# A decoder layer on eight cores: order of the feed-forward passes, and where weights are cast to bf16

## The edit

The passes of the first feed-forward (0) now all stand ahead of those of the second (1). The casts of the second feed-forward's 17 pieces are laid from pass 1, chunk 4, to pass 6, chunk 10, where they lay from pass 0's sixth output to pass 3, chunk 18. Pieces 0 to 5 of the first are not stored from their slots; their slots wait for no store, and the pieces are cast again, from memory to memory, at chunks 19 and 21 and in the first four outputs of pass 0. In the mixer, the transposes of a unit's attention weights (ptr) are emitted one event later, the same event as ScalarE's copy of them. The memory part (its loads, its norm and projection) starts at chunk 13 in place of 8, and some small loads and casts move back.

```diff
-PASSES = [(0, [0, 1], True), (0, [2], False), (0, [3], False), (0, [4], False), (1, [0], False), (0, [5], False),
-          (1, [1], False), (0, [6], False), (1, [2], False), (0, [7], False), (1, [3], False), (1, [4], False),
+PASSES = [(0, [0, 1], True), (0, [2], False), (0, [3], False), (0, [4], False), (0, [5], False), (0, [6], False),
+          (0, [7], False), (1, [0], False), (1, [1], False), (1, [2], False), (1, [3], False), (1, [4], False),
           (1, [5], False), (1, [6], False), (1, [7], True)]
+
+NLATE = 6
...
     for k in range(8):
-        put((0, "u", 0, 8 + k), "mem", k)
+        put((0, "u", 0, 13 + k), "mem", k)
...
-            if ph == 2 and 0 <= u - 1 < 12:
+            if ph == 3 and 0 <= u - 1 < 12:
                 ptr(t, u - 1)
...
-            if p == 0 and kind == "g" and a == 0 and b in (8, 10, 12):
-                i = (b - 8) // 2
+            if kind == "g" and a == 0 and (p, b) in ((0, 12), (1, 3), (1, 6)):
+                i = ((0, 12), (1, 3), (1, 6)).index((p, b))
                 c_in[3 + i].then_inc(act.dma_start(out=gpost[i][:], in_=g_post[i].partition_broadcast(128)), "gpost", 16)
...
                 s.wait_ge(pool, key)
-                scr_in[0][(n - NRING) % NPIECE].wait_ge(pool, "st")
+                if n - NRING >= NLATE:
+                    scr_in[0][n - NRING].wait_ge(pool, "st")
...
-        first = [n for n, pt in enumerate(PTS) if pt[0] == 0 and pt[1] == "o" and pt[2] == 5][0]
-        end = [n for n, pt in enumerate(PTS) if pt[0] == 3 and pt[1] == "g" and pt[3] == 18][0]
+        first = [n for n, pt in enumerate(PTS) if pt[0] == 1 and pt[1] == "g" and pt[3] == 4][0]
+        end = [n for n, pt in enumerate(PTS) if pt[0] == 6 and pt[1] == "g" and pt[3] == 10][0]
...
-                elif b == 9:
+                elif b == 13:
                     mkv_in.then_inc(pool.dma_start(out=wmix[:, 0:4096], in_=w_mkv), "mkv", 16)
-                elif b == 14:
+                elif b == 17:
...
-                elif b in (16, 18):
-                    k = b // 2 - 8
+                elif b in (18, 20):
+                    k = b // 2 - 9
                     mi_scr[k].then_inc(pool.dma_start(out=scr_mi[k], in_=w_mi[k]), "in", 16)
-            if p == 0 and kind == "o" and b == 0 and a in (1, 3):
-                mo_scr[a // 2].then_inc(pool.dma_start(out=scr_mo[a // 2], in_=w_mo[a // 2]), "in", 16)
+            if (p == 0 and kind == "g" and a == 0 and b in (19, 21)) or (p == 0 and kind == "o" and b == 1 and a < 4):
+                k = (b - 19) // 2 if kind == "g" else 2 + a
+                scr_in[0][k].then_inc(pool.dma_start(out=scr_ff[0][k], in_=w_ff[0][k]), "st", 16)
+            if p == 0 and kind == "o" and b == 0 and a in (5, 6):
+                mo_scr[a - 5].then_inc(pool.dma_start(out=scr_mo[a - 5], in_=w_mo[a - 5]), "in", 16)
...
                 for m in first_at.get(n, ()):
-                    keep_piece(m)
+                    if m >= NLATE:
+                        keep_piece(m)
```

## The computation

```python
x = x + 0.5 * rms_norm(swiglu(rms_norm(x, ln_ffn1_pre), w_ffn1_in, w_ffn1_out), ln_ffn1_post)
xn = rms_norm(x, ln_mix_pre)
q_swa, k_swa, v_swa, q_mem, x_rnn, g_rnn = split(xn @ w_in)
o = concat([window_attention(q_swa, k_swa, v_swa), memory_attention(q_mem, mk, mv), rg_lru(conv(x_rnn)) * gelu(g_rnn)])
x = x + rms_norm(o @ w_out, ln_mix_post)
x = x + 0.5 * rms_norm(swiglu(rms_norm(x, ln_ffn2_pre), w_ffn2_in, w_ffn2_out), ln_ffn2_post)
```

## Baseline

| | |
|---|---|
| time, median of 3 | 2620.97 us (2611.95 to 2761.49) |
| profiled execution, its time / its span | 2608.84 us / 2607.3 us |
| TensorE busy (PE) | 2432.6 us, 93% |
| VectorE / ScalarE / GpSimd busy | 1217.4 / 1016.5 / 196.5 us |
| DMA, 40 slices of 65.2 us, tenths, first ten | 9988797599 |
| granted clock, the same slices | 9899989999 |
| ring<-scr_ff, 238 loads of 1024 KB | 8.1 us to landing, median |
| ring<-w_ff, 17 casts into the ring | 15.3 us |
| scr_ff<-ring, 17 stores | 31.2 us |

### Profiler output for the unedited kernel

How to read it: one execution, slowest core, us unless ns; L and a number is a source line. 1 busy time by engine, 2 the same in 40 slices (tenths; PEclk the granted TensorE clock), 3 DMA queues, 4 the chain that set the end, 5 groups by cost and what they waited for, 6 DMA issues and landing times.

```text
span 2607.3 us, 38878 instructions; the slowest of 8 cores (2561.6 to 2607.3 us)
## 1 busy us (share of the span) xinstructions
PE 2432.6 (93%) x13150; PEld 1118.3 (43%) x13150; DVE 1217.4 (47%) x2129; ACT 1016.5 (39%) x2161; POOL 196.5 (8%) x476
## 2 busy tenths in 40 slices
PE   5799969999989999989978999999999999999998
PEld 2344434444434444444434444444444444444443
DVE  3333233654455365536433456435645653654342
ACT  4121123553354264436422347425534633642111
POOL 2010000001001000100110100100010010000000
PEclk9899989999999999999989999999999999999999
DMA  9988797599775645735598564653665547457531
GB/s 187 232 164 196 178 275 225 130 275 242 136 260 179 225 178 193 253 112 202 202 221 251 180 229 151 227 196 135 242 226 193 181 162 260 152 172 249 185 142 54
DMA packets 94208, 512.10 MB, mean 196 GB/s; under 512 B 14160, under 2 KB 14576, under 8 KB 53632
## 3 DMA queue, kind: packets, MB, share of 16 engines
q1 hardware_dynamic: 86048, 460.70, 51.9%
q0 software_dynamic: 7248, 47.32, 11.8%
q10 hardware_dynamic: 720, 1.61, 0.2%
HBM read 487.80 MB, written 93.20 MB: 223 GB/s over the span
## 4 chain that ended last, share of the span: by engine, by line
PE 75%; DMA 14%; ACT 3%; DVE 3%; issue 3%; SPq 1%; POOL 0%; DVEq 0%; ACTq 0%; POOLq 0%
PE ps L638 39%; PE ps L679 19%; PE ps L760 6%; PE ps L738 4%; DMA x_mid<-xsb 3%; DMA ring<-scr_ff 2%; DMA xsb<-x_mid 2%; DMA xsb<-mem_prompt 2%; PE psT L798 2%; PE psT L620 1%; PE ps L650 1%; DMA arena<-swa_kT 1%; DMA xsb<-x_prompt 1%; DMA ring<-w_ff 1%; PE ps L775 1%
## 5 line engine op out<-in xcount | busy, mean ns | idle before, releaser
L638 PE MATMUL ps<-xF,ring 128*128 128x512 bf16 x5280 | 1213.9, 383 | 11.8 <-DMA ring<-scr_ff 7.9
L638 PEld LDWEIGHTS ps<-xF,ring 128*128 128x128 bf16 x5280 | 504.3, 98 | 617.1 <-issue 60.0
L679 PE MATMUL ps<-ring,gT 128*128 128x512 bf16 x2640 | 610.3, 385 | 1.9 <-DMA ring<-scr_ff 1.7
L1282 DVE SCALAR_TENSOR_TENSOR tb<-tb,ps 128x512 f32<-128x512 f32 x352 | 241.0, 685 | 473.0 <-ACT tb L1023 472.5
L1023 ACT ACTIVATE tb<-ps 128x512 f32<-128x512 f32 x352 | 209.6, 596 | 547.8 <-PE ps L638 540.6
L679 PEld LDWEIGHTS ps<-ring,gT 128*128 128x128 bf16 x2640 | 255.1, 99 | 303.6 <-issue 25.2
L1287 DVE TENSOR_TENSOR gT<-tb,ps 128x512 bf16<-128x512 f32 x330 | 226.9, 687 | 188.1 <-PE ps L638 165.2
L1003 ACT ACTIVATE junk<-ps 128x1024 bf16<-128x1024 f32 (+1 forms) x99 | 101.1, 1021 | 395.3 <-PE ps L679 328.2
L1579 POOL TENSOR_SCALAR stat<-stat 128x1 f32<-128x1 f32 (+1 forms) x200 | 44.5, 223 | 2059.8 <-ACT junk L984 1091.0
L1096 ACT ACTIVATE arena<-ps,ust 128x256 bf16<-128x256 f32 (+1 forms) x384 | 175.5, 468 | 31.1 <-DVE ust L1361 31.0
L1253 DVE TENSOR_TENSOR xF<-psT,cs 128x1024 bf16<-128x1024 bf16 x60 | 73.4, 1224 | 209.4 <-PE psT L620 209.2
(11 more groups left out here) (193 smaller groups left out, 1663.0 us busy)
## 6 DMA issues: line engine op xcount, KB each, us to landing
ring<-scr_ff SPq DMA_DIRECT2D x238, 1024.0 KB, 8.1
xsb<-x_mid SPq DMA_DIRECT2D x96, 512.0 KB, 5.8
xsb<-x_prompt SPq DMA_DIRECT2D x64, 512.0 KB, 6.3
x_mid<-xsb SPq DMA_DIRECT2D x48, 512.0 KB, 7.8
wmix<-scr_mi SPq DMA_DIRECT2D x18, 1024.0 KB, 10.1
wmix<-scr_mo SPq DMA_DIRECT2D x18, 1024.0 KB, 9.4
ring<-w_ff POOLq DMA_DIRECT2D x17, 1024.0 KB, 15.3
scr_ff<-ring SPq DMA_DIRECT2D x17, 1024.0 KB, 31.2
```

Of the source, the lines that this page charges most:

```text
L638: m = pe.matmul(ps[:, k, :], lhsT=w[:, kc, c0:c0 + 128], rhs=x[:, kc, :], start=kc == 0, stop=kc == 7)
L679: m = pe.matmul(ps[0:pn, pk + half, :], lhsT=lt, rhs=out_piece(n)[:, fc % 4, half * 512:(half + 1) * 512], start=fc == 0, stop=fc == NFC - 1)
L1282: i = dve.scalar_tensor_tensor(out=t, in0=t, scalar=1.0, in1=ps[:, banks_at.get(("g",) + key, 0), :], op0=ALU.add, op1=ALU.mult)
```

## On the chip

Change in run time: +0.73%.

The change made the kernel slower: 2632.87 us median of 7 runs (lowest 2628.1) against 2612.86 us for the kernel before on the same chip (lowest 2609.56). The ratio is 1.0073, 95% interval 1.0056 to 1.0091, which is 15 to 24 us. The forecast was 2590 us, faster by 31 us. Kernels are compared by their ratio to the kernel before, run beside them on the same chip. In some runs one half of the chip runs at a lower clock, and the ratios leave these out, so that two runs remain of the kernel with all pieces stored.

What follows compares the result with a forecast made beforehand. The prediction took TensorE as the bound through most of the span, also waiting for DMA in the first 400 us. Terms 15 + 8 + 8 = 31 us off 2620.97 us gave 2590 us, range 2568 to 2612.

Steps and rivals of the forecast that it cites:

- The recasts add nothing on TensorE's path: Recasts, the thinner casts in passes 1 to 6 and the order of passes add and save nothing on TensorE's path.
- the two windows where TensorE already stood idle: 65 to 130 us (TensorE works 51.79 of 65 us, DMA 0.99 busy) and 325 to 390 us (44.35, DMA 1.01).
- The way to the other side: Recasts issued in pass 0's output phase land late, hold pass 1's ring loads and lengthen the 19.9 us wait: 2637 us.
- The wait of 13.2 us for a late row of mem_prompt goes, worth 15 us with its loss of clock: Gate chain, 65 to 130 us: 13 us go with about 5 of clock, less 3 for first weights: 15 us.
- 6 of the 19.9 us at the first mixer tile, and 2 us of clock: First mixer tile, 325 to 390 us: casts gone, six ring loads stay; 6 us back plus 2 of clock.
- 8 of the 20.1 us of transposes behind ScalarE's copy: Mixer: attention-weight transposes one step later hold psT for less time; 8 of 20.1 us of other transposes' waiting go.
- The waits of 10.0 us that were to stay: Mixer: waits of 10.0 us expected to stay when the attention-weight transposes move one step later.

## Looking back

### Why the prediction was wrong

The main cause of the measured slowdown is the recast of six weight pieces from memory to memory in pass 0. With the recasts taken out of the changed kernel and the six stores from the ring put back, the ratio to before went from 1.0073 to 0.9908, 43 us; with the recasts alone added to the kernel before, it was 1.0177, 46 us slower. Against it stands the one part that gained clearly: the transposes of the attention weights one event later, alone 0.9902, 26 us. The product with the order of passes and the later casts of the second feed-forward (alone 1.0008) is 1.0177 x 0.9902 x 1.0008 = 1.0085, beside the 1.0073 measured and within the intervals.

The prediction's steps, one by one:

- *The recasts add nothing on TensorE's path.* This is the step that failed, and it alone turns the sign: they cost 43 us. The forecast counted six stores of 1 MB out of a full DMA and did not price what replaced them. By the difference between kernels with and without them, a piece cast from memory to memory took about 10 us of all 16 DMA engines in the first 400 us, and a transfer of the same size on the stores' queue about 3 us on average. Six make some 62 us in place of 19; these are estimates, and for the stores alone the shares of the whole pages leave 1 to 5 us each. The trace of the kernel before had the warning, here over pass 0 and over 160 to 325 us (stretch, width, busy of PE, PEld, DVE, ACT, POOL; PEclk, DMA share, GB/s):

```profile
0.00:328.30 328.30, 282.21 (x1376) 127.58 (x1377) 107.72 (x157) 77.58 (x128) 35.68 (x87) 0.98 0.87 193
...
160.00:325.00 165.00, 163.26 (x784) 72.75 (x783) 56.77 (x79) 29.52 (x51) 15.33 (x34) 1.00 0.84 186
```

  A share of 0.87 leaves 43 us free in pass 0, and the forecast looked only at the two windows where TensorE already stood idle. From 160 to 325 us TensorE worked 163.26 of 165 us: nothing waits there yet, but a share of 0.84 leaves 26 us. Even with the casts of the second feed-forward moved out and all pieces stored it was 0.73, which leaves 45 us, and all six recasts are issued between 159 and 275 us. With them TensorE worked 114.98 us there, at a share of 0.95. Pass 0 ended 35 us later in the changed kernel than before, and 42 us later than with the same kernel storing all pieces.
- *The way to the other side.* The forecast held that late recasts would hold the ring loads of pass 1 and gave 2637 us. The 2637 us came close to the 2632.87 us measured, but by luck, as the path was another: inside pass 0 a 512 KB row of x_prompt came 61 us after it was asked for, VectorE stood at it, and TensorE waited 27.0 us for an output bank. TensorE's wait for ring loads in pass 1 was 1.2 us. SyncE's queue carries no casts, but the row stood in it behind six stores of 1 MB, which took 53.9 us to land; with all pieces stored, the same six took 14.1 us and the row 10.2 us. The Trainium skill, DMA: Bandwidth & Descriptors, Issuing engines are not separate DMA queues, says that transfers started by different engines run on the same 16 DMA engines and interleave. By that rule, the trace agrees: with the recasts GpSimd's queue rose from 42.8% to 55.8% of the first 400 us, and what came late were SyncE's stores and row. How much of the cost is the length of the casts is less clear: with plain copies of about 6 us in their place, pass 0 got 22 of its 42 us back, but the whole time only 12 of 43 us.
- *The wait of 13.2 us for a late row of mem_prompt goes, worth 15 us with its loss of clock.* It went: TensorE worked 64.68 of 65 us there at a clock of 1.00. But the memory part, moved later, met the recasts: ScalarE stood 26.3 us at the store of mem_p, and the gate chain 20.6 us. With all pieces stored that wait is 7.1 us, and pass 0 ended 7 us earlier than before (315.8 for 322.8 us). In the whole time what the later memory part and small loads gave is 0.9908 / (0.9902 x 1.0008) = 0.9998, no gain seen; taken together the intervals leave some 13 us open either way, so the 15 us are barely excluded, and a few us are not. The wait before was also not every core's: on cores 0 and 2 it was 1.2 and 0.8 us at its longest, on core 7 15.7 us.
- *6 of the 19.9 us at the first mixer tile, and 2 us of clock.* The 19.9 us wait is 16.9 us, but a second of 9.4 us follows it. Over all cores the waits there have a median of 21.7 us before and 23.2 us now, and in the 60 us after pass 0 TensorE worked 39.35 us at a clock of 0.83 before and 33.02 us at 0.77 now, each on the slowest core. So nothing came back in the changed kernel. With the order of passes and casts alone the waits were 16.7 us, 5 less, but the time did not move (1.0008).
- *8 of the 20.1 us of transposes behind ScalarE's copy.* Right in the mechanism, three times too small: with the transposes moved alone the 20.1 us fell to 0.9 us, the bank was held 3.5 us for 5.2 us in the unit looked at, and the time fell by 26 us. The waits of 10.0 us that were to stay are 9.7 us. 19 us are the wait itself. The other 7 lie within the interval (16 to 34 us).

With the recasts left out the kernel took 2588.56 and 2589.88 us, beside the 2590 us forecast. That is in part luck: the saving was 24 us and not 31, nearly all of it from the transposes, and the forecast counted from 2620.97 us, a median of three runs, where seven give 2612.86 us.

### What to carry to other kernels

A transfer taken out and one put in must both be priced in time of the DMA engines, per piece, from rows of the trace, and laid against what the share of that stage leaves free, also where nothing waits yet. When the DMA of a stage is nearly full, moving one transfer can move the wait and leave the time: with the memory part moved back ahead of the recasts the kernel took 2630.22 us, against 2632.87. A bank that two engines pass between them may be filled too early: here one line that let TensorE fill it in the event in which ScalarE empties it gave 26 us, and all the moved loads together nothing that was seen.

### What the runs showed of the hardware

- Estimates from the queues' shares in the first 400 us, beside other traffic: a cast of 128x4096 float32 to bf16 from memory to memory took about 10 us of all 16 DMA engines, a plain copy of the bf16 piece about 6 us, and 1.05 MB of the stores and loads on the other queue 3.1 us on average. That only GpSimd can start a cast stands in the Trainium skill, DMA: Bandwidth & Descriptors, SWDGE vs HWDGE vs iDMA; here all 23 casts into scr_ff were issued from POOLq, and no run tried another.
- A 512 KB load took 61 us from issue to landing in a stretch where the DMA share was 0.92 and six 1 MB stores had been issued ahead of it on the same queue, ten times the 6.0 us that is the median of its kind over the whole kernel. Behind the same six stores, without the recasts, it took 10.2 us.
- Neighbouring cores differ with the same program: in the profiled execution before, cores 0 and 2 ended pass 0 at 309.9 and 309.8 us, cores 1 and 3 at 327.0 and 327.5 us.
